# Constant products in two TensorE waits, another order of the first splits, and a first norm whose root is taken on five columns

**Profiler page.** One profiled execution on the slowest core, in us unless ns is written; L12 is line 12 of the kernel. 1 busy time (PEld: TensorE's weight loads), 2 busy tenths in 40 slices (PEclk: granted clock), 3 DMA queues, 4 the chain that ended last, 5 costly groups with the idle time before them and its releaser, 6 DMA issues.

```text
span 1406.4 us, 28640 instructions
## 1 busy us (share of the span) xinstructions
PE 1368.6 (97%) x12250; PEld 1273.4 (91%) x12250; DVE 829.8 (59%) x1247; ACT 612.5 (44%) x1044; POOL 728.1 (52%) x505
## 2 busy tenths in 40 slices
PE   6999989999999999999899999999999999999997
PEld 6778679999999999999899976767999999999997
DVE  5768866754545545577566556664585463545534
ACT  5223353644343444435666644442464344443432
POOL 3432204478788877333332253330447788888731
PEclk9999979999999999999999999999999999999998
DMA  9211202222222333522111287760223322222221
GB/s 224 67 36 57 94 1 90 91 90 90 91 91 95 102 105 107 179 77 84 34 46 53 106 314 278 299 251 14 74 79 96 110 95 91 91 90 91 90 91 64
DMA packets 123181, 148.67 MB, mean 106 GB/s; under 512 B 13552, under 2 KB 114160, under 8 KB 118832
## 3 DMA queue, kind: packets, MB, share of 16 engines
q1 hardware_dynamic: 115888, 104.90, 24.0%
q0 software_dynamic: 7168, 41.95, 8.0%
HBM read 142.81 MB, written 4.03 MB: 104 GB/s over the span
## 4 chain that ended last, share of the span: by engine, by line
PE 94%; DVE 3%; ACT 2%; issue 1%; DMA 0%; POOL 0%; DVEq 0%; SPq 0%; ACTq 0%
PE ps L1609 33%; PE ps L1756 20%; PE ps L1744 18%; PE ps L1888 5%; PE ps L1652 4%; PE ps L1928 3%; PE ps L1980 2%; ACT wh L678 1%; PE ps L1661 1%; PE ps L1673 1%; PE ps L1971 1%; PE ps L1989 0%; DMA raw<-w_pw 0%; PE ps L1833 0%; PE ps L1846 0%
## 5 line engine op out<-in xcount | busy, mean ns | idle before, releaser
L541 POOL TENSOR_TENSOR wl<-raw,wh 128x512 fp32r<-128x512 f32 (+2 forms) x252 | 439.9, 1747 | 441.8 <-ACT wh L678 441.5
L678 ACT ACTIVATE wh<-raw 128x512 fp32r<-128x512 f32 (+2 forms) x253 | 192.6, 762 | 376.3 <-PE ps L1609 204.4
L541 POOL TENSOR_TENSOR wl<-wuv,wh 128x512 fp32r<-128x512 f32 x104 | 135.3, 1312 | 78.1 <-ACT wh L678 78.1
L1609 PE MATMUL ps<-xh,wh 128*128 128x272 f32 x704 | 149.0, 293 | 15.1 <-DVE xl L1033 14.4
L1756 PE MATMUL ps<-mh,wl 128*128 128x272 f32 x768 | 158.6, 288 | 0.0
L1756 PE MATMUL ps<-mh,wh 128*128 128x272 f32 x768 | 158.6, 288 | 0.0
L1756 PE MATMUL ps<-ml,wh 128*128 128x272 f32 x768 | 158.3, 288 | 0.0
L1609 PE MATMUL ps<-xh,wl 128*128 128x272 f32 x704 | 145.5, 289 | 0.0
L1609 PE MATMUL ps<-xl,wh 128*128 128x272 f32 x704 | 145.4, 288 | 0.0
L1609 PEld LDWEIGHTS ps<-xh,wh 128*128 128x128 f32 x704 | 110.5, 189 | 26.3 <-POOL wl L541 12.6
L1756 PEld LDWEIGHTS ps<-ml,wh 128*128 128x128 f32 x768 | 120.3, 188 | 0.0
(11 more groups left out here) (316 smaller groups left out, 3053.5 us busy)
## 6 DMA issues: line engine op xcount, KB each, us to landing
raw<-w_up SPq DMA_DIRECT2D x32, 1024.0 KB, 5.4
raw<-w_down SPq DMA_DIRECT2D x32, 1024.0 KB, 5.0
raw<-w_pw SPq DMA_DIRECT2D x16, 512.0 KB, 5.3
raw<-w_pw SPq DMA_DIRECT2D x4, 1024.0 KB, 5.1
raw<-w_o SPq DMA_DIRECT2D x4, 1024.0 KB, 5.4
raw<-w_dq SPq DMA_DIRECT2D x3, 1024.0 KB, 5.5
raw<-w_uq SPq DMA_DIRECT2D x4, 768.0 KB, 4.3
x<-xT SPq DMA_DIRECT2D x4, 544.0 KB, 7.4
```

What stands on the lines that cost most here:

```text
L541: pf.tensor_tensor(weight(wl, u), weight_raw(u), f32(weight(wh, u)), ALU.subtract).then_inc(w_lo, 1)
L678: af.activation(weight(wh, u), weight_raw(u), ACT.Copy).then_inc(w_hi, 1)
L1609: m = tf.matmul(ps[:, bank_of(u) + bank, 0:width], w[:, k, :], a[:, k, part], start=(k == 0 and n == 0), stop=(k == nk - 1 and n == 2))
```

**Old kernel.**

| | before |
|---|---|
| median of 3 runs | 1409.71 us (1408.45 to 1410.66) |
| the profiled execution, its span | 1408.5 us, 1406.4 us |
| TensorE busy | 1368.6 us, 97% |
| VectorE, ScalarE, GpSimd busy | 59%, 44%, 52% |
| chain that ended last | TensorE 94%, VectorE 3%, ScalarE 2%, issue 1% |
| TensorE waits, longest | 12.3 us for the first inputs' residues (VectorE), 3.4 us for the LayerNorm's first chunk (VectorE) |
| sums by ones in product 1 | two fp32 matmuls of 272 columns, four records, 1.08 us at 24.68 us |
| reciprocal of the norm | VectorE, 128x544, 3.55 us at 26.62 us |

**Task.**

```python
def rmsnorm(x, g):
    y = x * lax.rsqrt(jnp.mean(x * x, axis=-1, keepdims=True) + RMS_EPS)
    return y * g

def conv_module(h, hist, w_pw1, b_pw1, w_dw, b_dw, g_ln, b_ln, w_pw2, b_pw2):
    a = h @ w_pw1 + b_pw1
    u = a[..., :D_MODEL] * jax.nn.sigmoid(a[..., D_MODEL:])
    ext = jnp.concatenate([hist, u], axis=1)
    v = depthwise_conv(ext, w_dw) + b_dw            # 31 taps
    v = layernorm(v, g_ln, b_ln)
    y = jax.nn.silu(v) @ w_pw2 + b_pw2
...
    h = rmsnorm(x, g_mix[l])                        # x: 1024 features x 544 tokens
    y, nh = conv_module(h, ...)
    x = x + y
```

**Modification.**

- Ahead of everything TensorE multiplies constants: seven fp32 products of 512 columns of zeros (acc2, set by a memset) by 1/D (invd), into a PSUM bank that is not read.
- ScalarE copies the second weights after the inputs instead of before them. VectorE makes the residues of weights 0, 1 and 2 (before: GpSimd 0 and 2, VectorE 1), and GpSimd starts with 3. The copy of weights 2 now comes in the middle of the squares, and that of weights 3 after them and before the root.
- The first norm's sums go to five columns (token on partition), the root and the reciprocal are taken on 128x5, and five small products with the identity spread the result over 544 tokens in PSUM, from where ScalarE copies it. Sums and spreading are in product 2, before k = 2 and k = 4 (before: sums in product 1, before k = 6).
- Before the product with w_pw2, while the LayerNorm's first chunk is made, TensorE multiplies 240 columns of constants by ones four times (fp32), into a bank that the product then begins.

```diff
--- before.py
+++ after.py
@@ -41,6 +41,8 @@
 GROUPS = P // SB
 PE_TAPS = 24
 EARLY = 2
+WARM = 7
+WARM_COLS = 240
 STAT_AFTER = {2: (0, 2), 3: (1, 3), 4: (4,), 5: (5,), 6: (6,), 7: (7,)}
 LAG = 3
 NH = 8
@@ -311,6 +313,7 @@
         setup = sem("setup")
         dve_at, act_at, pool_at = sem("dve_at"), sem("act_at"), sem("pool_at")
         gate_in, gate = sem("gate_in"), sem("gate")
+        warm, scale_out, scale_mm, scale_copy = sem("warm"), sem("scale_out"), sem("scale_mm"), sem("scale_copy")
         u_out = sem("u_out")
         diag_out, conv_mm, conv_used = sem("diag_out"), sem("conv_mm"), sem("conv_used")
         part_act, part_dve, fold_mm = sem("part_act"), sem("part_dve"), sem("fold_mm")
@@ -405,6 +408,7 @@
 
         blocks5 = [slice(j * P, (j + 1) * P) for j in range(4)] + [slice(T - P, T)]
         RSTD = ps[:, 4:6, :].rearrange("p a b -> p (a b)")[:, 0:T]
+        RSTD0 = ps[:, 6:8, :].rearrange("p a b -> p (a b)")[:, 0:T]
         def keys_at(n):
             return ps[:, RING[n % 4], :]
 
@@ -581,9 +585,7 @@
                 pf.tensor_tensor(diag[:, c % 2, 0:n, :], ident4.unsqueeze(1).to_broadcast([P, n, SB]),
                                  w.unsqueeze(2).to_broadcast([P, n, SB]), ALU.mult).then_inc(diag_out, 1)
 
-            low(0)
-            pool.wait_ge(w_lo, 2)
-            low(2)
+            pool.wait_ge(w_lo, 3)
             low(3)
             diagonals(0)
             pool.wait_ge(diag_out, 1)
@@ -720,20 +722,25 @@
             load_roots()
             act.wait_ge(s_vec, 16)
             high(0)
-            high(1)
             for c in range(DC):
                 if c % 2 == 0:
                     act.wait_ge(s_x[c // 2], 16)
                 split_hi(xh[:, c, :], x[:, c, :], V("g_mix0", c))
+            high(1)
             for c in range(DC):
                 square(x[:, c, :])
-            ahead(0)
-            root_of(D)
+                if c == DC // 2 - 1:
+                    ahead(0)
+            ahead(1)
+            root_in()
+            af.activation(rs[:, :], ps[:, 6, 0:5], ACT.Sqrt, bias=eps[:, 0:1], scale=1.0 / D).then_inc(root, 1)
+            act.wait_ge(scale_mm, 1)
+            af.activation(rstd[:, :], RSTD0, ACT.Copy).then_inc(scale_copy, 1)
             act.wait_ge(s_con, 16)
             for c in range(DC):
                 if c > 0:
                     ahead(2 * c)
-                ahead(2 * c + 1)
+                    ahead(2 * c + 1)
                 gate_()
                 af.activation(t1[:, :], t1[:, :], ACT.Sigmoid, bias=V("b_pw1", DC + c)).then_inc(gate, 1)
                 if c == DC - 1:
@@ -1059,16 +1066,26 @@
             df.memset(eps[:, 0:1], RMS_EPS).then_inc(setup, 1)
             df.memset(eps[:, 1:2], LN_EPS).then_inc(setup, 1)
             link(df.memset(ext[:, :, 0:HIST], 0.0))
-            link(df.memset(invd[:, :], 1.0 / D))
+            df.memset(invd[:, :], 1.0 / D).then_inc(warm, 1)
+            df.memset(acc2[:, :], 0.0).then_inc(warm, 1)
+            dve.wait_ge(warm, 2)
+
+            def weight_low(u):
+                dve.wait_ge(w_hi, u + 1)
+                df.tensor_tensor(weight(wl, u), weight_raw(u), f32(weight(wh, u)), ALU.subtract).then_inc(w_lo, 1)
+
             dve.wait_ge(s_vec, 16)
+            weight_low(0)
             for c in range(DC):
                 low(xl[:, c, :], x[:, c, :], xh[:, c, :], V("g_mix0", c))
-            dve.wait_ge(w_lo, 1)
-            dve.wait_ge(w_hi, 2)
-            df.tensor_tensor(weight(wl, 1), weight_raw(1), f32(weight(wh, 1)), ALU.subtract).then_inc(w_lo, 1)
+            weight_low(1)
             for c in range(DC):
                 add_square(c == 0)
-            reciprocal()
+                if c == DC // 2 - 1:
+                    weight_low(2)
+            root_()
+            df.reciprocal(rs[:, :], rs[:, :]).then_inc(scale_out, 1)
+            dve.wait_ge(scale_copy, 1)
             dve.wait_ge(s_hist, 16)
             dve.wait_ge(s_con, 16)
 
@@ -1588,7 +1605,7 @@
                 if units[u].out > 2:
                     pe.wait_ge(freed, units[u].out - 1)
 
-            def product(u, ah, al, fresh=False, cols=None, norm_at=None, early_at=None):
+            def product(u, ah, al, fresh=False, cols=None, norm_at=None, scale_at=None, early_at=None):
 
                 begin(u)
                 hw, lw = weight(wh, u), weight(wl, u)
@@ -1598,8 +1615,9 @@
                     if fresh:
                         lo_(fresh)
                     if k == norm_at:
-                        pe.wait_ge(s_con, 16)
-                        sums()
+                        first_sums()
+                    if k == scale_at:
+                        first_scales()
                     if k == early_at:
                         pe.wait_ge(half_sum, 1)
                         pe.wait_ge(part_act, GROUPS * (EARLY + 1))
@@ -1618,6 +1636,25 @@
                 for h in range(2):
                     m = tf.matmul(ps[:, 6 + h, 0:HALF], ones, acc[:, h * HALF:(h + 1) * HALF], start=True, stop=True)
                 m.then_inc(sum_mm, 1)
+
+            def first_sums():
+
+                pe.wait_ge(s_con, 16)
+                nsum[0] += 1
+                pe.wait_ge(sq_used, NORMS[0])
+                root_()
+                for j, b in enumerate(blocks5):
+                    m = tf.matmul(ps[:, 6, j:j + 1], acc[:, b], ones[:, 0:1], start=True, stop=True)
+                m.then_inc(sum_mm, 1)
+
+            def first_scales():
+
+                pe.wait_ge(scale_out, 1)
+                for j in range(5):
+                    at = slice(0, P) if j < 4 else slice(P - NS, P)
+                    m = tf.matmul(RSTD0[:, j * P:j * P + (P if j < 4 else NS)], rs[:, j:j + 1].to_broadcast([P, P]), ident[:, at],
+                                  start=True, stop=True)
+                m.then_inc(scale_mm, 1)
 
             def query_sums():
 
@@ -1687,11 +1724,14 @@
                     m = chunk(u + 1, k)
                 m.then_inc(mm, 1)
 
+            pe.wait_ge(warm, 2)
+            for i in range(WARM):
+                tf.matmul(ps[:, 7, :], invd[:, :], acc2[:, 0:NP], start=True, stop=True)
             product(0, xh, xl, True)
-            product(1, xh, xl, norm_at=6)
+            product(1, xh, xl)
             for c in range(DC):
                 if c + 1 < DC:
-                    product(2 * c + 2, xh, xl)
+                    product(2 * c + 2, xh, xl, norm_at=2 if c == 0 else None, scale_at=4 if c == 0 else None)
                 if 0 < c < DC - 1:
                     fold_products(c - 1)
                 if c + 1 < DC:
@@ -1731,6 +1771,8 @@
                 m = tf.matmul(RSTD[:, j * P:j * P + (P if j < 4 else NS)], rs[:, j:j + 1].to_broadcast([P, P]), ident[:, at],
                               start=True, stop=True)
             m.then_inc(rs_mm, 1)
+            for i in range(4):
+                tf.matmul(ps[:, 0, 0:WARM_COLS], ones, con[:, 0:WARM_COLS], start=True, stop=True)
             product_pair(U_PW2, mh, ml)
             for c in range(2, DC):
                 product(U_PW2 + c, mh, ml)
```

**Outcome.** The kernel needs nearly the same time, 0.23% more.

| | before | changed |
|---|---|---|
| median of 34 runs each | 1408.30 us (1405.88 to 1410.86) | 1412.21 us (1406.41 to 1418.28) |
| ratio to before, 95% interval | | 1.0023 [1.0015, 1.0031], about 3.2 us |
| profiled execution, its span | 1408.5 us, 1406.4 us | 1410.36 us, 1408.6 us |

The kernel became slower by 0.23%. The ratio is estimated from all runs; the two medians themselves lie 3.9 us apart. Its executions also spread more widely, 12 us against 5. The profiled execution of the changed kernel is one of its quicker ones, so the traces account for 2.2 us of span and not for the whole difference of the medians.

A forecast was written before the change was run, and what follows sets the result against it. TensorE was taken to bound the kernel, busy 97% of the span. A net 1.2 us from the first stretch and 0.9 from the LayerNorm summed to 2.1 us, giving 1407.6 us, range 1406.0 to 1409.6.

The forecast's parts named there:

- The first product's start: First stretch: without the second weights' copy ahead and with VectorE's shorter residue, near 11.2 us, about 1.1 us earlier.
- its full rate: First stretch: seven constant products end near 10 us and leave TensorE at full rate; nine slow pairs had cost 1.9 us.
- the prices of the sums: First stretch: five-column sums about 1.0 us and spreading 1.2, against 0.9 for the old sums: 1.3 us more.
- A wait of 0.4 us for the second weights' residue: After the first product, ending near 17.3 instead of 20.2 us, TensorE waits about 0.4; 2.5 us gained.
- nine half-rate pairs: Start of the first product: nine pairs at 0.45 instead of 0.25 us cost 1.9 us.
- Net 1.2 us: First stretch: 2.5 us gained, less 1.3 us more for sums and spreading, leaves 1.2 us.
- The reciprocal that goes is off the path: First norm: the removed 3.55 us reciprocal is not on the path, so no gain was counted for it.
- The LayerNorm term: After the LayerNorm's 3.44 us wait: four products bring full clock back sooner, saving under 1.5 us, taken as 0.9.
- The way to a slower time that the forecast named: Clock drops after the early products, or they end after 12 us; LayerNorm's four delay its product: 1410.5 us; slower 0.04.

**Why the prediction was wrong.**

1407.6 us was forecast, most likely within 0.2%, and 1412.21 was measured, slower by 0.23% [0.15, 0.31].

The main cause is a wait that the forecast had not looked for. TensorE stands idle for 2.27 us ahead of its first convolution taps, for VectorE's drain of product 2. The drain stands behind four small VectorE products, and one of these is held up for 2.1 us beside a residue that GpSimd now starts 3.6 us earlier than before (33.73 instead of 37.36 us). With the four constant products in the LayerNorm's wait taken out, the kernel took 1411.39 us (1.0015 of before, interval 1.0006 to 1.0025). With GpSimd's residue held back in addition, and nothing else changed, the four small products took 1.40 instead of 3.49 us, the wait fell from 2.27 to 0.20 us, and the kernel took 1408.05 us (0.9995 [0.9985, 1.0005]). With VectorE's drain moved ahead of the small products instead, it took 1408.97 us (0.9996 [0.9987, 1.0005]). Each ratio is to the kernel before as measured beside it. Two different ways of taking the wait away bring back the whole loss of the first stretch, 0.15 to 0.2%. That is some two thirds of the measured 0.23%; the rest stays open.

Step by step:

- The first product's start (forecast about 11.2 us, measured 10.90), its full rate, and the prices of the sums (1.0 forecast, 1.17 measured) and of the spreading (1.2, 1.20) held. A wait of 0.4 us for the second weights' residue was forecast and did not come: that residue ended at 16.78 us, and product 1 began at 17.13. At the end of product 3 TensorE was 1.7 us ahead of the profile of the kernel before, where 1.2 was forecast.
- That lead rests on one execution. The forecast read nine half-rate pairs from it and priced them at 1.9 us (nine pairs at 0.45 instead of 0.25 are 1.8). A second profile of the same code up to this point has six such pairs and starts its taps 1.4 us earlier, which leaves a lead of 0.3. How much a typical execution gains is open.
- "Net 1.2 us" is the step that failed. It took a lead of TensorE at the end of product 3 for a lead of the kernel, on the ground that TensorE is busy 97% of the time. The next thing TensorE needs is VectorE's drain of product 2. In the profile before it was ready at 38.19 us and wanted at 39.15: the slack was 1.0 us, less than the lead, so that even with the drain at its old time TensorE, done at 37.47, would have waited 0.7 us. And the drain came 1.44 us later than before. The forecast asked when TensorE would be done, and not when the others would be. With the wait taken away in the two ways above, the kernel was 0.6 us under before, with intervals from 2.1 us faster to 0.7 slower; so it is not shown that the 1.2 us are there even then.
- When GpSimd would start was not in the forecast. Its residues follow ScalarE's copies, and the copy of weights 3 waits for the end of product 1, which came 4.0 us sooner (copy at 23.36 instead of 27.39 us). VectorE did not come forward with them: its small products began at 33.90 us, before at 33.46. The residue of weights 2 that VectorE took over from GpSimd is not what freed GpSimd, which had stood idle for 2.05 us behind it (read from the traces; no run moved it back).
- The collision could have been read from the profile before, where VectorE's 128x32 tensor_scalar took 1.32 us beside GpSimd's diagonals (median 1.17 of 8, shortest 0.24).
- "The reciprocal that goes is off the path" held, and brought nothing. ScalarE's load of the sigmoid's table, done before at 28.47 us inside a wait for VectorE, now came behind it, and VectorE went on 1.28 us late; loading it early again changed nothing (1409.78 us, 1.0014 [1.0004, 1.0023]), since the small products then ran into two instructions of GpSimd and took 4.78 us.
- The wait can cost more than its length. Of the four profiled executions with a wait of 2 us or more at this place, two show the granted clock at 0.50 behind it, and the stretch from the first to the second taps took them 21.45 and 22.28 us; the other two, and the four without such a wait, took 19.83 to 19.86. How often it happens was not counted.
- The LayerNorm term, 0.9 us forecast, did not come. The three profiled executions with the four products took 22.84, 23.59 and 24.54 us from the spreading to the third product of w_pw2, the five without them 22.81 to 23.08. The clock did come up early, as said, but the forecast left out that TensorE then works only 1.46 of 3 us, and that the clock can fall again, as it did in all three, in the changed kernel at 199 us, just where work piles up. The four alone on the kernel before gave 1409.26 us, 0.9994 [0.9978, 1.0011]; whether they help or harm on average stays open, and so does the rest of the measured loss, 1.0023 against 1.0015, whose intervals overlap. The changed kernel's wide spread comes with them: the kernels that have them spread over 12, 11 and 8 us, all others over 4.5 to 5.8.
- The way to a slower time that the forecast named, a clock that falls in the gap behind the seven constant products at the start, did not happen: they took 9.2 us from 2.08 us on and left no gap, and the second pair behind them took 0.42 us. Without the seven the kernel took 1414.07 us, 1.9 us more.

The Trainium skill, GPSIMD Engine Reference, section 1 (Specifications), states that GpSimd's SBUF interfaces are shared with VectorE, with contention for instructions of VectorE that have two SBUF inputs or use a 2-port mode. The traces agree for the two clear cases: a product with two SBUF inputs was held up (2.50 us for 0.41), and a drain that reads PSUM and one SBUF tensor was not (0.72). The 128x32 tensor_scalar was held up too (2.42 us for 0.24); no trace shows which mode it ran in.

The Trainium skill, TensorE: Matmul & The Clock Gate, section "HAM oscillation — how this bites in real kernels", describes a kernel in which TensorE waits some 3 to 5 us for data between bursts, the clock falls in the wait, and each next burst starts slow. The traces here are mixed: behind a wait of 4.47 us the clock was 0.50; behind one of 2.27 us it was 0.50 in one execution and 1.00 in another (the changed kernel's profile, 38 to 46 us), and it was 1.00 behind one of 2.02 us.

**What to carry to other kernels.**

When an engine that is busy 97% of the time gains a microsecond, look up when the next thing that it waits for is ready in the old trace; the gain ends at that slack. A lead of one engine also moves what the others do for it: GpSimd's residues came forward with TensorE, and VectorE's work did not. Where GpSimd and VectorE work on SBUF together, look for what the next large instruction of GpSimd will fall on, and look in the old trace for VectorE's instructions whose median is far above their shortest. Before constants are put into a wait to hold the clock, look at how busy TensorE is behind the wait; here it was busy for 1.46 of 3 us, and the clock fell again.

**What the runs showed of the hardware.**

- In the cases looked at, an instruction of VectorE was held until GpSimd's large one beside it ended, whatever its own length: a 128x248 product of 0.41 us took 2.50, a 128x32 tensor_scalar of 0.24 us took 2.42. GpSimd's small integer instructions (128x8 and 128x4) beside the same four products left them at 1.40 us.
- At the very start the profile's granted clock reads 1.00 (12.00 to 16.30 us of the kernel before) while the pairs take 0.66 us and start 0.45 apart, half the rate of the 0.41 and 0.25 that follow. There the duration of a pair tells the rate, and not the clock column.
- Executions of the same code differ by where the clock falls. The LayerNorm's small products, from their start to the spreading, took 9.65 us in the profile of the kernel before (clock 0.68 over 180 to 190 us) and 12.63 in that of the same kernel with the four products put behind them (0.50), where all of this part is the same.
